# VectorE alone makes the low parts of w_out, the last w_out blocks stand whole ahead of the routing, and dt is projected transposed

## What was changed

VectorE makes both halves of every w_out block's low part, and the semaphore of GpSimd's halves goes. VectorE's splits of the fourth and sixth w_out blocks move ahead of the sums of squares and of the first additions to h; TensorE takes the sums of squares one quarter later. All four quarters of the last two blocks are multiplied before the transposes, and both tiles' logits follow each other; of the repeated bias products one of each is left. At the start dt is projected as 16 heads x 256 tokens, copied, and transposed back behind the first w_in block; its cumulative sums are taken behind the third block instead of the second.

```diff
         def dve_cols(b):
-            return slice(0, 1024) if b >= LAST else slice(0, 2048)
+            return slice(0, 2048)
...
-            def split_lo(b):
-                pool.wait_ge(hi_ready, 2 * b + 2)
-                pool.tensor_tensor(wlo[:, b % 2, 1024:2048], wblk[:, b % WSLOTS, 1024:2048],
-                                   whi[:, b % 2, 1024:2048].bitcast(F32), ALU.subtract).then_inc(lo_pool, 1)
...
             split_lo(0)
+            dve.wait_ge(dt_ps, 1)
+            dve.tensor_copy(dtT[0:HEADS, :], ps[0:HEADS, 3, 0:T]).then_inc(dtT_ready, 1)
             split_lo(1)
-            dve.wait_ge(dt_ps, 1)
+            dve.wait_ge(dt_ps, 2)
...
+            split_lo(LAST + 3)
             for g in range(GROUPS):
                 dve.wait_ge(g_squared, g + 1)
...
-            split_lo(LAST + 3)
...
+            split_lo(LAST + 5)
             dve.wait_ge(mix_rstd_ready, 1)
             add_group(0, 0)
-            split_lo(LAST + 5)
             split_lo(LAST + 6)
             add_group(1, 4)
             split_lo(LAST + 7)
...
-            add_group(2, 0, range(3))
+            add_group(2, 0)
             copy_hT(0, 0)
             copy_hT(0, 1)
             copy_hT(1, 0)
             for n, t in enumerate((1, 0)):
-                if n == 1:
-                    add_group(2, 0, (3,))
...
-                for t in range(TT):
-                    mm = pe.matmul(ps[:, 2 + t, 0:HEADS], xnT[:, k, t * P:t * P + P], wdt[:, k, :],
-                                   start=(k == 0), stop=(k == KD - 1))
+                mm = pe.matmul(ps[0:HEADS, 3, 0:T], wdt[:, k, :], xnT[:, k, :],
+                               start=(k == 0), stop=(k == KD - 1))
...
                 w_in_block(b, b % 4)
-                if b == 1:
+                if b == 0:
+                    pe.wait_ge(dtT_ready, 1)
+                    for t in range(TT):
+                        mm = pe.transpose(ps[:, 2, t * HEADS:t * HEADS + HEADS],
+                                          dtT[0:HEADS, t * P:t * P + P], ident[0:HEADS, 0:HEADS])
+                    mm.then_inc(dt_ps, 1)
+                if b == 2:
                     pe.wait_ge(adt_ready, 1)
...
-                        if (i, r) == (3, 2):
+                        if (i, r) == (3, 3):
                             square_sums()
...
-                if (n, r) == (0, 3):
-                    hT_half(0, 0)
-                    hT_half(0, 1)
-                    hT_half(1, 0)
-                    logits(0, (0, 1)).then_inc(logit_ps, 1)
-                    logits(1, (0,))
-
+            hT_half(0, 0)
+            hT_half(0, 1)
+            hT_half(1, 0)
+            hT_half(1, 1)
+            logits(0, (0, 1)).then_inc(logit_ps, 1)
+            logits(1, (0, 1)).then_inc(logit_ps, 1)
             pe.wait_ge(bias_parts_ready, len(BIAS_PIECES))
-            bias(0, (2,) * 3)
-            hT_half(1, 1)
-            bias(0, (3,) * 3, None)
-            logits(1, (1,)).then_inc(logit_ps, 1)
-            bias(0, (0,) * 6)
+            bias(0, (2, 3, 0), None)
...
-                if isinstance(rnd, int):
-                    bias(g0, (1,) * 3, None)
                 gather(g0, 0)
                 if isinstance(rnd, int):
-                    bias(g0, (1,) * 4, 1)
+                    bias(g0, (1,), 1)
```

More of the change, by code:

```diff
@@ L302, in hybrid_layer @@
         dt_ps = sem("dt_ps")
+        dtT_ready = sem("dtT_ready")
         dtx_ready = sem("dtx_ready")
@@ L312, in hybrid_layer @@
         lo_dve = sem("lo_dve")
-        lo_pool = sem("lo_pool")
         sc_lo_ready = sem("sc_lo_ready")
@@ L406, in hybrid_layer @@
         BLOCKS = LAST + OUT_BLOCKS
-        def pool_parts(b):
-            return b - LAST + 1
         def dve_cols(b):
-            return slice(0, 1024) if b >= LAST else slice(0, 2048)
+            return slice(0, 2048)
         def wait_block(eng, b):
@@ L472, in w_out_block @@
                 sp.wait_ge(lo_dve, b - WSLOTS + 1)
-                if i >= WSLOTS:
-                    sp.wait_ge(lo_pool, pool_parts(b - WSLOTS))
                 sp.dma_start(wblk[:, b % WSLOTS, :].rearrange("p (k n) -> p k n", k=2),
@@ L585, in _ @@
             sp.wait_ge(lo_dve, BLOCKS)
-            sp.wait_ge(lo_pool, pool_parts(BLOCKS - 1))
             sp.dma_start(early, chunk_rows(EARLY % 2, EARLY // 2)[:, 0:3072]).then_inc(ring_full[EARLY - 1], 16)
@@ L668, in _ @@
             sc_squares(2)
-            for b in (LAST, LAST + 1):
-                split_lo(b)
             sc_squares(3)
@@ L680, in bias_lo @@
                 pool.wait_ge(bias_hi_ready, 2 * n + 2)
-                pool.wait_ge(lo_pool, min(4 + n, pool_parts(BLOCKS - 1)))
+                pool.wait_ge(wr_ready, 1)
                 pool.tensor_tensor(parts_[E:2 * E, cols], raw[E:2 * E, cols], bias_hi[E:2 * E, :].bitcast(F32),
@@ L989, in _ @@
             split_lo(0)
+            dve.wait_ge(dt_ps, 1)
+            dve.tensor_copy(dtT[0:HEADS, :], ps[0:HEADS, 3, 0:T]).then_inc(dtT_ready, 1)
             split_lo(1)
-            dve.wait_ge(dt_ps, 1)
+            dve.wait_ge(dt_ps, 2)
             dve.wait_ge(dt_rows_loaded, 32)
             chain.step(dve.tensor_tensor(dt_y.rearrange("p (c e) -> p c e", c=TT),
-                                         ps[:, 2:4, 0:HEADS],
+                                         ps[:, 2, 0:TT * HEADS].rearrange("p (c e) -> p c e", c=TT),
                                          spread(dtb_row, 1, TT), ALU.add))
@@ L1427, in _ @@
                     pe.wait_ge(conv_sum, b - 3)
+                elif b == 2:
+                    pe.wait_ge(dtx_ready, 1)
                 w_in_block(b, b % 4)
-                if b == 1:
+                if b == 0:
[4 more added lines that the diff above has]
+                    mm.then_inc(dt_ps, 1)
+                if b == 2:
                     pe.wait_ge(adt_ready, 1)
@@ L1563, in wait_parts @@
                 pe.wait_ge(lo_dve, b + 1)
-                pe.wait_ge(lo_pool, pool_parts(b))
             def square_sums():
```

## The computation

```python
def mixer_block(xn, w_in, ...):
    proj = xn @ w_in                      # 1024 x 5648
    z, xbc, dt_raw, g_b, g_c, u = jnp.split(proj, PROJ_SPLITS, axis=-1)
    xbc = jax.nn.silu(causal_depthwise_conv(xbc, ssd_conv_w) + ssd_conv_b)
    dt = jax.nn.softplus(dt_raw + dt_bias)          # 16 heads
    y = ssd_chunked_scan(...)                       # two chunks of 128 tokens
    y_ssd = gated_group_rms_norm(y, z, ssd_norm_w, N_GROUPS)
    y_sc = rms_norm(g_b * causal_depthwise_conv(g_c * u, sc_conv_w), sc_norm_w)
    return jnp.concatenate([y_ssd, y_sc], axis=-1) @ w_out      # 2048 x 1024

h = x + mixer_block(rms_norm(x, norm1_w), ...)
xf = rms_norm(h, norm2_w)
top_logit, top_idx = lax.top_k(xf @ w_router + b_router, 4)     # 32 experts
# each expert: (up + 1) * gate * sigmoid(1.702 * gate), gate/up clipped at 7; 12 MB of weights
h = h + moe_block(xf, ...)
out = rms_norm(h, final_norm_w)
```

## Where the time went without the edit

| | |
|---|---|
| median of 3 runs | 1162.36 us (1161.06 to 1162.97) |
| the profiled execution: time, span | 1161.15 us, 1159.4 us |
| TensorE busy | 1080.4 us, 93% |
| VectorE, ScalarE, GpSimd busy | 352.6, 202.5, 55.2 us |
| DMA | 441.50 MB, mean 381 GB/s |
| mean granted clock of TensorE | 0.97 |
| chain that ended last, by engine | TensorE 61%, DMA 34% |
| TensorE's idle time ahead of L1654, by DMA of the ring | 54.8 us of 59.0 us |

### One profiled run, no edit

The page is one execution under the profiler, slowest core; times in us unless marked ns, Lnnn a source line. Parts: engine busy times, 40 slices in busy tenths (PEclk is TensorE's granted clock), DMA queues, the critical chain, the costliest instruction groups (busy, mean ns, idle before and its releaser), DMA issues.

```text
span 1159.4 us, 13609 instructions
## 1 busy us (share of the span) xinstructions
PE 1080.4 (93%) x5496; PEld 544.5 (47%) x5496; DVE 352.6 (30%) x554; ACT 202.5 (17%) x290; POOL 55.2 (5%) x61
## 2 busy tenths in 40 slices
PE   8999998999999989898989898989898989898986
PEld 7999987634434333433343333333333333333432
DVE  5988885313212121212121212121212121211212
ACT  5646454301010000000000000001000101010102
POOL 1001056100000000000000000000000000000000
PEclk8999999799999999999999999999999999999999
DMA  9755589679999999999999999999999999999994
GB/s 272 276 182 167 179 324 347 252 274 370 429 428 426 428 427 431 427 428 431 427 428 429 427 431 427 429 430 427 429 428 427 431 427 429 429 427 429 428 418 177
DMA packets 60065, 441.50 MB, mean 381 GB/s; under 512 B 6528, under 2 KB 29180, under 8 KB 35132
## 3 DMA queue, kind: packets, MB, share of 16 engines
q1 hardware_dynamic: 57980, 436.87, 91.5%
q0 software_dynamic: 464, 3.69, 0.8%
q10 hardware_dynamic: 1584, 0.43, 0.2%
HBM read 439.90 MB, written 1.06 MB: 380 GB/s over the span
## 4 chain that ended last, share of the span: by engine, by line
PE 61%; DMA 34%; DVE 1%; ACT 1%; issue 1%; POOL 1%; SPq 1%; ACTq 0%; DVEq 0%; POOLq 0%
PE ps L1654 35%; DMA ring<-in_w_gate_up 34%; PE ps L1639 6%; PE ps L1414 4%; PE ps L1415 4%; PE ps L1420 4%; PE ps L1732 2%; PE ps L1554 1%; PE ps L1558 1%; PE ps L1555 1%; PE ps L1511 1%; PE ps L1770 1%; PE ps L1726 1%; ACT whi L744 1%; POOL wlo L636 0%
## 5 line engine op out<-in xcount | busy, mean ns | idle before, releaser
L1654 PE MATMUL ps<-ring,work 128*64 128x512 f32 x3040 | 693.7, 608 | 59.0 <-DMA ring<-in_w_gate_up 54.8
L1654 PEld LDWEIGHTS ps<-ring,work 128*64 128x64 f32 x3040 | 226.2, 140 | 499.2 <-issue 480.5
L1313 DVE TENSOR_SCALAR work<-ps 128x512 f32<-128x512 f32 x32 | 22.1, 692 | 435.0 <-PE ps L1654 434.4
L906 ACT ACTIVATE work<-work 128x512 f32<-128x512 f32 x32 | 20.2, 631 | 538.6 <-DVE work L1313 537.1
L1338 DVE TENSOR_TENSOR work<-work,ps 128x512 f32<-128x512 f32 x60 | 41.3, 688 | 223.5 <-PE ps L1770 223.5
L1414 PE MATMUL ps<-xg,whi 128*128 128x256 f32 x352 | 88.5, 288 | 0.4 <-ACT whi L744 0.4
L1415 PE MATMUL ps<-xg,whi 128*128 128x256 f32 x352 | 87.7, 286 | 0.0
L744 ACT ACTIVATE whi<-work 128x1024 fp32r<-128x1024 f32 x60 | 60.1, 1051 | 64.2 <-PE ps L1420 47.5
L1639 PEld LDWEIGHTS ps<-work 128*128 128x128 f32 x512 | 63.8, 199 | 14.4 <-issue 14.4
L1414 PEld LDWEIGHTS ps<-xg,whi 128*128 128x128 f32 x352 | 68.6, 195 | 0.9 <-issue 0.9
L1415 PEld LDWEIGHTS ps<-xg,whi 128*128 128x128 f32 x352 | 68.7, 195 | 0.2 <-issue 0.2
(11 more groups left out here) (211 smaller groups left out, 630.9 us busy)
## 6 DMA issues: line engine op xcount, KB each, us to landing
ring<-in_w_gate_up SPq DMA_DIRECT2D x123, 2048.0 KB, 26.5
ring<-in_w_down SPq DMA_DIRECT2D x59, 2048.0 KB, 26.8
work<-in_w_in SPq DMA_DIRECT2D x22, 1024.0 KB, 5.6
work<-in_w_out SPq DMA_DIRECT2D x8, 1024.0 KB, 5.0
ring<-in_w_down SPq DMA_DIRECT2D x8, 1024.0 KB, 7.0
ring<-in_w_gate_up SPq DMA_DIRECT2D x6, 1024.0 KB, 24.8
ring<-acum_scratch POOLq DMA_DIRECT2D x1, 2048.0 KB, 10.1
work<-in_w_gate_up SPq DMA_DIRECT2D x1, 2048.0 KB, 12.9
```

Of the source, the lines that this page charges most:

```text
L1654: mm = pe.matmul(ps[a * 64:a * 64 + 64, bank, :], lhs[:, a * 64:a * 64 + 64], w[a], start=first, stop=last, skip_group_check=True)
```

## Timing with the edit

The kernel now needs 0.63% less time.

| | before | changed |
|---|---|---|
| median | 1161.89 us (1161.06 to 1162.97, 4 runs) | 1154.24 us (1153.86 to 1156.15, 4 runs) |
| the profiled execution: time, span | 1161.15 us, 1159.4 us | 1153.86 us, 1152.1 us |
| changed / before | | 0.9937 (95% interval 0.9920 to 0.9954) |
| first expert product starts | 227.65 us | 218.36 us |
| idle time ahead of the expert products, by DMA of the ring | 54.8 us | 57.0 us |

The change made the kernel 7.65 us faster, 0.6%. The forecast was 1154.9 us. In a later set the two medians were 1158.74 and 1152.47 us, 6.3 us apart.

A forecast was written before the change was run, and what follows sets the result against it. The weight stream bounds the kernel from about 260 us, TensorE and what it waits for until then. Terms 3 + 3.5 + 1 = 7.5 us off 1162.4 us gave about 1154.9 us, range 1150.5 to 1160.5 us.

The forecast's parts named there:

- The stream passes a shift on: Weight stream from about 260 us: DMA share 1.00, so its end moves by as much as the first expert product does.
- The output projection, 3 us: w_out blocks: less slowing of VectorE by GpSimd and a lost TensorE wait, against longer VectorE splits; net 3 us off.
- The step that GpSimd's leaving would pay for VectorE's longer splits: Output projection: four VectorE operations get 2.2 us shorter without GpSimd; each whole block costs VectorE about 1.1 us more.
- The delay that the forecast put at 2 us: First two w_out blocks, in VectorE's busiest stretch: whole low parts may start the projection some 2 us later.
- the wait of 2.31 us: TensorE ahead of the fourth w_out block: the wait goes, and the half-clock stretch behind it should shrink.
- The routing, 3.5 us: Routing ahead of the first expert product: earlier logits and fewer filler products, 4 us less, minus 0.5 us.
- the second token tile's logits: Routing: these come about 2 us sooner, as the fourth quarter's work is no longer split round the first tile's routing.
- The part for the repeated products, 2 us: Routing: TensorE's filler products end after what they filled for was ready; dropping them is worth about 2 us.
- The start, 1 us: dt product at the start: streaming tokens past 16 columns of weights may keep the clock up, 1 us less.
- The way to the other side: Delayed first two w_out blocks and half clock through the first expert's steps cost 3 us net, 1165 us; slower: chance 0.06.

## Review

### Why the forecast of 7.5 us came true, and which of its terms did not

The forecast took 3 us off the output projection, 3.5 us off the routing and 1 us off the start, and let the sum pass whole to the end, 1154.9 us; measured were 1154.24 us against 1161.89 us, 7.65 us less. Measured again in a later set it was 6.3 us less (1152.47 against 1158.74 us). That the first measurement lies within 0.2 us of the forecast is luck: single executions of the kernel before alone spread over 10 us, and two errors of about 2 us in the sum cancelled.

The main cause: TensorE reaches the first expert product at 218.4 instead of 227.7 us, 9.3 us earlier, and with it the weight stream runs ahead. Two parts make it. The stretch from the first product of the last w_out block to the first expert product, which holds the routing, shrinks from 25.7 to 20.2 us, by 5.5 us; and that last block starts 3.8 us earlier. Putting the routing part back alone took the kernel to 0.9984 of before (0.9967 to 1.0000), where the changed kernel has 0.9937 and, measured again, 0.9950: by these ratios more than half of the gain is the routing's, though the intervals are nearly as wide as the difference. In that kernel's one trace the first expert product came 2.8 us later, of the 9.3 us.

**The stream passes a shift on.** Right. Some 800 us on, SyncE's loads still stood 9.1 us earlier (1033.85 against 1042.91 us), with the DMA engines at a share of 1.00 and 425 GB/s.

**The output projection, 3 us.** The sixth w_out block is done 3.6 us earlier (193.5 against 197.1 us), about the size forecast, but for other reasons in part. The step that GpSimd's leaving would pay for VectorE's longer splits was wrong. It rested on four operations that take 3.82 us beside GpSimd and 1.66 us without. They did fall to 1.67 us, yet with GpSimd's halves of the low parts put back alone the sixth block was done 2.3 us earlier still, at 191.2 us, and the kernel was at 0.9923 of before (0.9901 to 0.9945). Of the 2.2 us that the four operations saved, TensorE had waited for only about 0.8 us (0.79 us before, 0.84 us with the halves back, ahead of the third block). The delay that the forecast put at 2 us came as forecast, 1.9 us, and all of it lay on the path, since the longer split stands ahead of the last operand of the first w_out product; behind the longer rest the clock fell as well. What gained is the place of the fourth block's split, ahead of the sums of squares: the wait of 2.31 us went, also with GpSimd's halves back, and with it the half clock at 178 to 182 us (granted 0.58 before, 1.00 without the wait). With the halves back, the stretch from the first w_out product to the end of the sixth block took 35.6 us where it took 40.1 us before: 4.5 us for the order of VectorE's work alone.

**The routing, 3.5 us.** Too small: 5.5 us in the trace. For the second token tile's logits the forecast took 2 us; VectorE began to route that tile 13.0 us behind the first product of the last block instead of 16.5 us, 3.5 us sooner, a part of it by the clock. With the old order and the repeated bias products both back the stretch was 23.2 us long and the first expert product came 2.8 us later (221.2 us). The other 2.5 us of the 5.5 us is the clock: the same instructions took 25.7 us in the trace of before, with the clock down from 212 us on but for some 3 us, and 23.2 us in this one, with the clock up to 215 us. That share differs from one execution to the next and is no sure part of any single time. But the new order takes the clock out of the stretch: in all six traces that have it, 20.2 to 20.4 us, wherever the clock fell, as TensorE waits there for VectorE. The times fit this, without proving it: in the later set 17 executions of the kernel before took 1154.4 to 1164.2 us and eight of the changed kernel 1152.0 to 1154.3 us, 2.3 us less at the fast end and 9.8 us less at the slow end.

The part for the repeated products, 2 us, stays unsettled. Put back alone, in the new order, they moved the first expert product by only 0.2 us (218.5 against 218.4 us), in an execution whose clock never fell there. But it was the fastest of seven by 3.0 us, and over all seven the kernel was at 0.9964 of before (0.9950 to 0.9977), 1.6 to 3.1 us behind the changed kernel's 0.9950 and 0.9937. No run has the old order without the repeats, so the two are not told apart in the 2.8 us.

**The start, 1 us.** The mechanism was right: the first w_in block's products follow each other in 0.12 us where they took 0.21 us, and the second block starts at 22.4 instead of 24.0 us. It reached w_out as 1.0 us: with dt projected as before, w_out began at 158.4 instead of 157.4 us. What became of it behind that is open. In the two traces it was gone: with the old dt the clock did not fall behind the wait of 2.69 us, and the first expert product came at 217.7 us against 218.0 us. The ratios are equal too, 0.9951 and 0.9950 of before, but the medians of the two kernels, measured in one set, are 1153.87 and 1152.47 us.

**What the sum left out.** The last 64 down products, partly at half clock behind a rest of 2.22 us, took 15.65 us instead of 13.95 us and gave 1.7 us back; that is why 9.3 us at the first expert product became 7.3 us of span. It is no accident of one execution: without added products in that rest they took 15.3 to 16.0 us in all six traces of the changed kernel and its variants, behind rests of 1.6 to 2.2 us. With eight more products in the rest they took 13.95 us. In the kernel before the slow stretch fell on the 64 products ahead of these. So the total was met because a routing gain 2 us over the forecast met a loss at the end of nearly that size.

**The way to the other side** was a net loss of 3 us from the delay of the first blocks and a clock that stays down. Its first half happened: the first w_out product came 0.5 us later than before, in spite of a w_in that ended 1.3 us earlier. The fourth block's wait outweighed it. The first expert's products did start at half clock, for about 5 us, but so they had before.

The Trainium skill, page "SBUF — State Buffer", "Who interferes with whom", says that a VectorE instruction with two SBUF inputs contends with a GpSimd instruction that reads SBUF, and one with at most one SBUF input outside the 2-port modes does not. The trace agrees: the operations of two SBUF inputs took 3.82 us beside GpSimd and 1.67 us without it, and those whose second input is in PSUM took 1.00 us for two beside it and without it.

### What to carry to other kernels

An engine slowed by its neighbour costs only where something waits for it: before moving work to relieve it, follow the consumer's wait, here that of TensorE for `gsc_lo`, the last operand of the first w_out product, and see whether the moved work lands ahead of it. Here 0.8 us of 2.2 us of relief counted, and all of the 1.9 us of delay. The place of an operation in an engine's order can be worth more than who does it. In front of a saturated stream every microsecond counts whole, but a few microseconds of TensorE's rest can be paid for at half clock right behind, so add such stretches to the sum and trust traces of several executions. Where VectorE sets a stretch at either clock of TensorE, the stretch can hold its length, as the routing did here (20.2 to 20.4 us in six traces), so compare the slow end of the executions as well as the median.

### What the runs showed of the hardware that was not expected

- Products with 16 streamed columns (32 records in 4.35 us) were followed by half clock in the first w_in block (granted 0.50 from 15 to 20 us, in both traces that have them), 0.21 us a product; 256 streamed columns over 16 columns of weights (16 records in 3.63 us) were followed by full clock (1.00 in all six traces), 0.12 us a product, though the rest behind them was longer, 0.99 against 0.37 us.
- The same rest of 2.69 us ahead of w_out was followed by a fall of the clock in five traces of six that have it (a granted clock of 0.57 to 0.70 from 158 to 162 us) and not in the sixth (1.00), the one with dt as before, in which the work behind the rest began 1 us later. That decided 1.3 us between the two traces of the last set. The Trainium skill, page "TensorE: Matmul & The Clock Gate", Part 1, says that the clock's transitions vary from run to run, since what watches the activity runs free of the kernel. The two traces of the changed kernel agree: behind the same rest the first w_out product ran at full clock in one (granted 1.00 from 154 to 158 us) and at half clock in the other (0.87).
- The kernel before, unchanged, took from 1154.4 to 1164.4 us in 36 single executions of the two later sets, 0.9% from end to end, where its first four had spread over 1.9 us. Seven to ten executions of a kernel did not resolve differences of 0.2% from it.
